# Forgetting attention: decays of the keys fetched as repeated rows, and added with the causal mask on VectorE

## What was changed

The decays C (8 heads on 8 partitions, 512 keys) are stored to a scratch in HBM, and read back as rows repeated over 64 partitions for each head, into a tile of 128 partitions, 4 pairs and 512 keys; each pair has a semaphore of its own. The two products that put decays and mask into the bank are gone, and with them the matrix `head_pick`. VectorE adds the decay rows to the scores of the bank into `probs`, then the mask on the last 128 columns there, and takes the maximum from there; each of the three waits for the one before. ScalarE's exponential works in place in `probs`. A bank is free for new scores once the first addition is done, and the wait for the transposes of the unit three before stands ahead of the first addition instead of the exponential.

```diff
@@ -2365,14 +2365,17 @@
 
 
 
+
     pairs, parts = FH // 2, NX // FD
     units = [(p, s) for p in range(pairs) for s in range(parts)]
     DEPTH = 3
-    with ExitStack() as own, core.stage("crow", "laid", "scored", "maxed", "exped", "inverted", "normed", "turned",
-                                        "moved", "out", "stored") as (
-            block, crow, laid, scored, maxed, exped, inverted, normed, turned, moved, out, stored):
+    with ExitStack() as own, core.stage("crow", "laid", "scored", "added", "maxed", "exped", "inverted", "normed",
+                                        "turned", "moved", "out", "stored", "decays_copied", "decays_kept",
+                                        *[f"decays{p}" for p in range(pairs)]) as (
+            block, crow, laid, scored, added, maxed, exped, inverted, normed, turned, moved, out, stored,
+            decays_copied, decays_kept, *decays):
         C = core.sb(own, "neg_c", NX)
-        pick = core.sb(own, "head_pick", FH, FD)
+        CR = core.sb(own, "neg_c_rows", pairs, NX)
         mask = core.sb(own, "causal", 2, P)
         Pr = core.sb(own, "probs", DEPTH, NX)
         nm = core.sb(own, "neg_max", DEPTH)
@@ -2386,6 +2389,13 @@
 
         @block.sync
         def _(sp):
+            kept = core.row_dram[0:FH * TX, :].rearrange("(h t) k -> h (t k)", t=TX)
+            sp.wait_ge(decays_copied, 1)
+            sp.dma_start(kept, C[0:FH, :]).then_inc(decays_kept, 16)
+            sp.wait_ge(decays_kept, 16)
+            for p in range(pairs):
+                for r, h in enumerate(heads):
+                    sp.dma_start(CR[h, p, :], kept[2 * p + r, :].partition_broadcast(FD)).then_inc(decays[p], 16)
             core.ring.feed(sp, last_load)
 
         @block.tensor
@@ -2394,13 +2404,10 @@
                 p, s = units[u]
                 w = width(u)
                 if u >= DEPTH:
-                    pe.wait_ge(exped, u - DEPTH + 1)
+                    pe.wait_ge(added, 2 * (u - DEPTH) + 1)
                 bank = core.bank[u % DEPTH]
-                pe.matmul(bank[:, 0:w], pick[0:FH, 2 * p:2 * p + 2, :].rearrange("p h c -> p (h c)"), C[0:FH, 0:w],
-                          start=True, stop=False)
-                pe.matmul(bank[:, w - P:w], core.ident[:], mask[:, s % 2, :], start=False, stop=False)
                 for h in heads:
-                    last = pe.matmul(bank[h, 0:w], QT[h, p, s * FD:(s + 1) * FD], KT_[h, p, 0:w], start=False, stop=True)
+                    last = pe.matmul(bank[h, 0:w], QT[h, p, s * FD:(s + 1) * FD], KT_[h, p, 0:w], start=True, stop=True)
                 last.then_inc(scored, 1)
 
             def turn(u):
@@ -2429,7 +2436,6 @@
                     last = pe.matmul(core.bank[7][0:FH, t * P:(t + 1) * P], nlf[:, j, :],
                                      core.tri[:, FWD, :] if j == t else core.ones[:], start=(j == 0), stop=(j == t))
             last.then_inc(crow, 1)
-            pe.wait_ge(laid, 5)
             for u in range(len(units)):
                 score(u)
                 if u >= 2:
@@ -2459,9 +2465,7 @@
             for u in range(len(units)):
                 b, w = u % DEPTH, width(u)
                 act.wait_ge(maxed, u + 1)
-                if u >= DEPTH:
-                    act.wait_ge(turned, u - DEPTH + 1)
-                act.activation(Pr[:, b, 0:w], core.bank[b][:, 0:w], ACT.Exp, bias=nm[:, b:b + 1],
+                act.activation(Pr[:, b, 0:w], Pr[:, b, 0:w], ACT.Exp, bias=nm[:, b:b + 1],
                                accum_out=sm[:, b:b + 1]).then_inc(exped, 1)
                 if u >= 2:
                     move(u - 2)
@@ -2480,17 +2484,26 @@
                 dve.wait_ge(inverted, u + 1)
                 dve.tensor_scalar(Pr[:, b, 0:w], Pr[:, b, 0:w], ri[:, b:b + 1], None, ALU.mult).then_inc(normed, 1)
 
-            dve.tensor_copy(pick[0:FH], core.ident[0:FH, 0:FH].unsqueeze(2).to_broadcast([FH, FH, FD])).then_inc(laid, 1)
             dve.memset(mask[:, 1, 0:FD], 0.0)
             dve.memset(mask[:, 0, FD:], MASKED).then_inc(laid, 1)
             for n, h in enumerate(heads):
                 dve.tensor_scalar(mask[h, 0, 0:FD], core.strict[h, BWD, h], MASKED, None, ALU.mult)
                 dve.tensor_scalar(mask[h, 1, FD:], core.strict[h, BWD, h], MASKED, None, ALU.mult).then_inc(laid, 1)
             dve.wait_ge(crow, 1)
-            dve.tensor_copy(C[0:FH, :], core.bank[7][0:FH, :]).then_inc(laid, 1)
+            dve.tensor_copy(C[0:FH, :], core.bank[7][0:FH, :]).then_inc(decays_copied, 1)
+            dve.wait_ge(laid, 3)
             for u in range(len(units)):
+                (p, s), w, scores = units[u], width(u), Pr[:, u % DEPTH, :]
                 dve.wait_ge(scored, u + 1)
-                dve.tensor_reduce(nm[:, u % DEPTH:u % DEPTH + 1], core.bank[u % DEPTH][:, 0:width(u)], AX.X, ALU.max,
+                if s == 0:
+                    dve.wait_ge(decays[p], 32)
+                if u >= DEPTH:
+                    dve.wait_ge(turned, u - DEPTH + 1)
+                dve.tensor_tensor(scores[:, 0:w], core.bank[u % DEPTH][:, 0:w], CR[:, p, 0:w], ALU.add).then_inc(added, 1)
+                dve.wait_ge(added, 2 * u + 1)
+                dve.tensor_tensor(scores[:, w - P:w], scores[:, w - P:w], mask[:, s % 2, :], ALU.add).then_inc(added, 1)
+                dve.wait_ge(added, 2 * u + 2)
+                dve.tensor_reduce(nm[:, u % DEPTH:u % DEPTH + 1], scores[:, 0:w], AX.X, ALU.max,
                                   negate=True).then_inc(maxed, 1)
                 if u >= 1:
                     norm(u - 1)
```

## The program it belongs to

```python
def forgetting_attention(q, k, v, log_f):
    """q,k,v: (B,S,H,Dh); log_f: (B,S,H) float32. Returns (B,S,H*Dh).
    logit[t,s] = q_t.k_s/sqrt(Dh) + c_t - c_s, c = cumsum(log f), s <= t."""
    ...
        s = jnp.einsum('bhqd,bshd->bhqs', qb, k, preferred_element_type=jnp.float32)
        s = s * scale + cb[..., None] - c[:, :, None, :]
        q_pos = i * Q_BLOCK + jnp.arange(Q_BLOCK, dtype=jnp.int32)
        mask = k_pos[None, :] <= q_pos[:, None]
        s = jnp.where(mask, s, -jnp.inf)
        p = jax.nn.softmax(s, axis=-1)
        return jnp.einsum('bhqs,bshd->bqhd', p.astype(v.dtype), v)
```

## Baseline

| | before |
|---|---|
| median of 3 runs | 4472.39 us (4469.45 to 4480.24) |
| the profiled execution | 4468.36 us, span 4466.2 us |
| mean granted TensorE clock | 0.949 |
| busy: TensorE / its weight loads / VectorE / ScalarE / GpSimd | 88% / 58% / 44% / 21% / 11% |
| DMA | 681.61 MB, mean 153 GB/s |

### One profiled run, no edit

The page is one execution under the profiler, slowest core; times in us unless marked ns, Lnnn a source line. Parts: engine busy times, 40 slices in busy tenths (PEclk is TensorE's granted clock), DMA queues, the critical chain, the costliest instruction groups (busy, mean ns, idle before and its releaser), DMA issues. The chain is left out here.

```text
span 4466.2 us, 66355 instructions
## 1 busy us (share of the span) xinstructions
PE 3918.4 (88%) x27976; PEld 2569.0 (58%) x27976; DVE 1967.3 (44%) x3633; ACT 950.7 (21%) x2285; POOL 474.0 (11%) x582
## 2 busy tenths in 40 slices
PE   5989999995999969899899687775998999898998
PEld 3577568772444436565677332232457878457877
DVE  2667457555222213463655411113135455565455
ACT  3434334411000012341531100001122000341000
POOL 0023013100111110340510011110000000000000
PEclk8999999997999989899999799998999999999999
DMA  5510430026999961211212699995201222122221
GB/s 202 188 40 7 151 105 17 20 77 242 384 386 387 392 229 38 71 44 57 86 51 73 236 390 390 391 399 182 92 24 57 95 76 90 57 81 75 85 85 52
DMA packets 249350, 681.61 MB, mean 153 GB/s; under 512 B 17105, under 2 KB 35166, under 8 KB 249054
## 3 DMA queue, kind: packets, MB, share of 16 engines
q1 hardware_dynamic: 234462, 656.39, 39.3%
q0 software_dynamic: 14592, 20.98, 2.3%
HBM read 653.90 MB, written 23.43 MB: 152 GB/s over the span
## 5 line engine op out<-in xcount | busy, mean ns | idle before, releaser
L716 PE MATMUL bank<-hT_b,weight_ring 128*128 128x384 f32 x1792 | 589.6, 489 | 3.1 <-PEq L178 2.4
L716 PEld LDWEIGHTS bank<-hT_b,weight_ring 128*128 128x128 f32 x1792 | 337.7, 190 | 248.9 <-issue 24.0
L2906 PE MATMUL bank<-weight_ring,xs_b 128*32 128x512 f32 x2640 | 318.6, 635 | 61.6 <-DMA weight_ring<-in_moe_w_up 55.4
L2906 PE MATMUL bank<-weight_ring_extra_b,xs_b 128*32 128x512 f32 x2480 | 275.3, 594 | 33.4 <-DMA weight_ring_extra_b<-in_moe_w_up 33.4
L2906 PEld LDWEIGHTS bank<-weight_ring,xs_b 128*32 128x32 f32 x2640 | 84.4, 116 | 269.8 <-issue 185.0
L2963 ACT ACTIVATE moe_silu_b<-bank 128x256 f32<-128x256 f32 x80 | 25.5, 383 | 1002.8 <-PE bank L2906 1002.8
L2139 PE MATMUL bank<-mixed_b,swiglu_sums_b 128*128 128x256 f32 x1056 | 235.2, 379 | 4.1 <-DVE swiglu_sums_b L2186 4.1
L2974 DVE TENSOR_SCALAR xs_b<-bank,factor_b,mod_b 128x64 f32<-128x64 f32 (+1 forms) x384 | 95.4, 324 | 298.2 <-PE bank L2889 298.2
L2139 PEld LDWEIGHTS bank<-mixed_b,swiglu_sums_b 128*128 128x128 f32 x1056 | 200.5, 190 | 32.0 <-issue 4.9
L2875 POOL DMA_INDIRECT residual<-moe_out_b,slot_row_parts x80 | 124.0, 1549 | 723.1 <-DVE moe_out_b L2988 708.5
L2906 PEld LDWEIGHTS bank<-weight_ring_extra_b,xs_b 128*32 128x32 f32 x2480 | 78.6, 110 | 208.5 <-issue 177.5
(11 more groups left out here) (532 smaller groups left out, 6808.1 us busy)
## 6 DMA issues: line engine op xcount, KB each, us to landing
weight_ring_extra_b<-in_moe_w_down SPq DMA_DIRECT2D x34, 2048.0 KB, 25.6
weight_ring<-in_moe_w_gate SPq DMA_DIRECT2D x66, 1024.0 KB, 16.5
weight_ring<-in_moe_w_up SPq DMA_DIRECT2D x66, 1024.0 KB, 20.1
weight_ring_extra_b<-in_moe_w_gate SPq DMA_DIRECT2D x62, 1024.0 KB, 17.6
weight_ring_extra_b<-in_moe_w_up SPq DMA_DIRECT2D x62, 1024.0 KB, 19.1
weight_ring<-in_moe_w_down SPq DMA_DIRECT2D x30, 2048.0 KB, 23.9
weight_ring<-in_ada_w SPq DMA_DIRECT2D x24, 2048.0 KB, 8.0
weight_ring<-in_ssd_w_in SPq DMA_DIRECT2D x12, 2048.0 KB, 8.0
```

The lines of the kernel that those rows point to most:

```text
L716: last = pe.matmul(acc, w[:, k, c * P:(c + 1) * P], hT[:, k, h * half:(h + 1) * half], start=(k == 0), stop=(k == KT - 1))
L2906: last = pe.matmul(in_bank(g)[lanes[c], :], xs[:, e % 2, kt, g * GROUP:(g + 1) * GROUP], w[:, k, :, c * COLS:(c + 1) * COLS], start=(kt == 0),
```

## Measured

About level: a run takes 0.42% less time than it did.

The kernel takes 4455.84 us after the change (median of 12 runs, 4451.70 to 4469.90) and 4478.59 us before it in the same series (12 runs, 4469.45 to 4492.10). The ratio over the runs is put at 0.9958, 95% interval 0.9948 to 0.9969: 0.42% faster, or about 19 us. The two medians lie further apart, 22.8 us, which is a quotient of 0.9949, at the edge of that interval. The profiled execution after took 4455.42 us with a span of 4453.2 us. It lies at the median of its series; the profiled one of before, 4468.36 us, is faster than every one of those 12 runs of before. The two traces therefore show less of a gain, 13.0 us of span, than the medians do.

A forecast was written before the change was run, and what follows sets the result against it. TensorE was taken to bound the stage before, VectorE the loop after. Loop 90.8 us to about 64, less 7.4 us of later start, saves about 19 us: 4453 us, 8 times in 10 between 4442 and 4468.

The forecast's parts named there:

- TensorE bounds the loop, and loses 30.1 and 17.6 us of products: Attention loop: TensorE, busy 91.67 of 93.5 us, loses 30.1 us of decay rows and 17.6 of mask, keeping about 44.
- VectorE has 56 us of work, and sets the pace: Loop after: VectorE keeps 30.77 us, gains additions of 15.7 and some 9 us, and bounds it at some 56 us.
- Value products between two scores stop VectorE for 8 us: Loop: value products of the first three pairs, between two scores, each stop VectorE some 2.6 us, 8 us together.
- The fetch delays the first addition by 7.4 us: Stage start: store and read-back, behind or beside a weight load, put the first addition near 3225 us, 7.4 us later.
- The tail stays: After the loop: the tail, one set of value products, was expected to stay as before.
- The sum: Whole stage: 90.8 - 64 - 7.4, about 19 us saved, and with it 4453 us.
- The way to a slower kernel: Stage: TensorE, partly idle and awaiting the fetch, gets the lower clock throughout; near 4488 us; slower by over 0.3%: 0.09.

## Afterwards

### Why the prediction was right, and where it missed

The prediction was that the kernel gets faster, by 19 us to 4453 us, as the attention loop stops being bound by TensorE and becomes bound by VectorE, less a late start behind the fetch. The median measured is 4455.84 us, and the kernel is 0.42% faster than before (interval 0.31 to 0.52%). The direction, the time and the change of the bound came out; the terms came out unevenly.

**The main cause.** The gain comes from taking the products that spread the decays off TensorE. With the decays alone moved, and the mask left as a product, the ratio was 0.9956, that of the whole change (0.9958). With the mask alone moved it was 0.9994. With all of the change in place, but TensorE doing both products besides into a bank that nobody reads, it was 1.0041. And these products were dear for their form more than for their columns: summed over 128 rows instead of 8, with the same number of products and columns and nothing moved, the kernel before took 0.9930 of its time. Two things carry that. The granted clock was 1.00 in the whole stage, where the profiled kernel before had 0.50 to 0.56 for 24 us; its first pair of heads took 29.15 us and the later ones 20.38. And at a clock of 1.00 a pair still took 17.65 us instead of 20.38, as the weights of the product behind were loaded while the decays' product ran. As an estimate, the four pairs at 2.7 us each make 10.9 of the 22.8 us that the loop lost by the 128 rows; the other 12 us lie in the first pair, where the clock before was low.

**"TensorE bounds the loop, and loses 30.1 and 17.6 us of products."** Right that it was the bound, wrong to add busy times taken at two clocks as if each were time given back. Moving the mask's 17.6 us alone gave nothing that could be measured (0.9994), with TensorE at a clock of 0.60 in the stage of the run that was traced. With the decays' product over 128 rows, where the clock was 1.00, the mask's move shortened a pair of heads from 17.65 to 16.48 us, 4.7 us in four pairs. What TensorE keeps was put at 44 us; it was busy 57.76 us in the stage after, at a clock of 0.80.

**"VectorE has 56 us of work, and sets the pace."** Right: the loop took 67.99 us, and 57.3 without the 10.7 us in which VectorE waited for scores. The two additions took 15.6 and 9.3 us, forecast as 15.7 and 9.

**"Value products between two scores stop VectorE for 8 us."** The sum came out: the three waits behind value products were 2.48, 3.63 and 1.80 us, 7.9 together, if unevenly. A term was missing: 2.8 us more of waiting came where scores of units of 256 and 384 columns ran at the lower clock (1.12 us for a 256-wide one that takes 0.65 at 1.00). With it VectorE waited 10.7 us for scores, and the loop, forecast at 64 us, took 68.

**"The fetch delays the first addition by 7.4 us."** Nearly: the first addition came 10.25 us behind the copy of the decays, 8.2 us later than the first reduction did before. The reason given, a weight load ahead of the store, fits the trace: the store of 16 KB took 5.6 us until the reads went out. With the fetch, and so the decays, left out the stage was 11.1 us shorter and the ratio 0.9937 instead of 0.9958, so by the ratios the fetch takes back a third of what the moved products bring.

**"The tail stays."** It grew by 0.87 us; the granted clock in it was 0.61, and 0.75 before.

**The sum.** The terms forecast 19 us in the stage, and the two traces show 13.8: the loop took 4 us more than forecast, and the late start and the tail 0.8 and 0.9 more. The runs differ by more than the traces, by 0.42% or about 19 us (the medians by 22.8), because the profiled run of before took 4468.36 us, where the medians of before in three series were 4474 to 4479 us. So the forecast saving was met partly by luck: ordinary runs of before are slower than the one whose stage was read. Where they lose it stays open, as no trace of one was taken. The clock of this stage is one candidate, as such runs have a lower mean clock. But other stretches vary as well: the traces with the decays alone moved, and with the two products kept beside the change, reached the stage 7 and 15 us later than the one after the change, at a clock of 0.92 and 0.91 in the first 400 us of the program instead of 0.95.

**The way to a slower kernel** that was named, a lower clock throughout, came only in part: with TensorE idle behind the fetch the granted clock was 0.50 from about 3223 to 3233 us, but over the loop it was 0.83, and 0.85 before. The row that it leaned on, 0.68 from 3216 to 3222 us before the change, is of a TensorE busy 5.68 of 6.00 us and not of an idle one. A lower clock in most of the stage did come in the two kernels that kept the products over 8 rows and put work on VectorE: 0.60 with the mask alone moved, and 0.75 with the products kept beside the change. Both traces are of the slowest run of their kernel; the medians were 4474 us, as before, and 4497 us.

### What to carry to other kernels

Before work is moved off TensorE, look at the shape of the product and at its granted clock: a product over a few rows can cost the clock and the lead of the next weight load, and widening it with rows that add nothing may bring more than moving it away (0.9930 against 0.9958 here). Busy times added up over a stretch of mixed clocks are no price; take the period of the loop at one clock. A small round trip through memory at a stage's start can wait behind weights already queued: here the store took 5.6 us of a delay of 9.5. Issuing it earlier, or keeping it off the first unit's path, is worth a try; no run here did.

### What the runs showed of the hardware that was not expected

TensorE was busy for 12.00 of 12.00 us and was granted 0.50 in the kernel before (3223 to 3235 us), went on so to about 3245 us with no pause, and was granted 1.00 from 3247 us on with the same kinds of products. With the product that spreads the decays summed over 128 rows instead of 8, it was granted 1.00 in the whole stage. The Trainium skill, page "TensorE: Matmul & The Clock Gate", section "What's actually happening", says that the clock is set by how busy TensorE has been. These rows do not follow that if the busy share is read from the profile; the measurement decides.

Less work did not make TensorE quicker. With the mask's products taken away and its additions on VectorE the kernel took 0.9994 of the time of before. In the one trace of it, the slowest of its 12 runs, the products that spread the decays took 689 ns in the mean instead of 553, at a clock of 0.60 in the stage, which lasted 112.2 us instead of 99.7.

The five runs with those products over 128 rows spread over 5.3 us (4443.32 to 4448.62), the nine of before beside them over 13.3 us. The form of these products is not all that makes the time uncertain, though: the kernel after the change has none of them, and its 12 runs spread over 18.2 us.
